# One transformer kernel on one core: chunk splits moved behind the tails, GpSimd's preparation of a mixer moved ahead of the gate's end, squares taken per tile, and half of the differential output turned at head 6

## The diff under test

- In ScalarE's and VectorE's programs the `take()` before the work of the mixer's tail now stands behind it, and the last of the four takes of the gate product stands between the two tiles of the gate mix. The tanh results of layer 1 go to another part of `work`.
- GpSimd loads and clears what layer i's mixer needs in a new function `prepare(i)`, which waits only for `x` ahead of the gate; before, it did so behind the gate mix, the squares and the column turn. The table `fox_cum` moves to another buffer, and the clearing of `fox_v` now comes last.
- The squares of `x` for the mixer's and the MLP's norm are called for each tile; those of a mixer directly behind the turn of each tile.
- The turn of the norm's scales into a row (`r_row`) is done with the second chunk of columns (n == 1) instead of the first, in the differential and the forgetting mixer.
- In the forgetting mixer VectorE takes two chunks before it splits the gate weights `fox_wf`, and two behind that, instead of all four behind.
- In the differential mixer the turns 0 and 1 of the output (heads 0 to 3) move from behind the loop over heads into its step `values(6)`, on all three engines, ahead of VectorE's `sub_norm(1)` of step 7.

The diff, with context lines cut:

```diff
--- before.py
+++ after.py
@@ -398,6 +398,7 @@
     ple_y = ctx_rows
+    ple_tanh = lambda i, t, ch: work[:, 8192 * (i == 1) + t * D + ch * 512:8192 * (i == 1) + t * D + ch * 512 + 512]
     LAST_SCORE = [("score", 0, 7, 1), ("score", 1, 15, 1), ("score", 2, 15), ("score", 3, 7, 1)]
@@ -422,7 +423,7 @@
     fox_p = [view(ctx_rows[:, :, :], a * 384, [[1, 384]]) for a in range(4)]
-    fox_cum = view(ctx_rows[:, :, :], 1536, [[SEQ, TT], [1, SEQ]])
+    fox_cum = cmp_bias[:, :].rearrange("p (t n) -> p t n", t=TT)
     fox_wf = work[:, 12032:12160].rearrange("p (k n) -> p k n", k=KT)
@@ -811,7 +812,7 @@
             step.then_inc(*mark("chunk_used", c))
-            if n == 0 and signal in ("qk_cols", "nsa_natural"):
+            if (n == 1 and signal == "qk_cols") or (n == 0 and signal == "nsa_natural"):
                 for t in range(TT):
@@ -883,8 +884,9 @@
                         freed[2 * t + h // 4] = ("da_normed", i, h // 4, t)
-
-            pipelined(KT, scores, None, None, turn, values)
+                if h == 6:
+                    turn_o(0)
+                    turn_o(1)
 
@@ -896,8 +898,7 @@
 
-            turn_o(0)
-            turn_o(1)
+            pipelined(KT, scores, None, None, turn, values)
             rows_product((slim_h, slim_l), 4, f"mix{i}", lambda n: ("o_lo", i, n), first_bank=4, end=False)
@@ -1273,11 +1274,10 @@
 
-        def rms_squares(key, x_key, r):
-            for t in range(TT):
-                for ch in range(2):
-                    w.wait_ge(*at("x", x_key, t, ch))
-                spare_square(x_rows[:, t, :], r[:, t:t + 1], (0, 1), D, "rms_square", key, t)
+        def rms_square(key, x_key, r, t):
+            for ch in range(2):
+                w.wait_ge(*at("x", x_key, t, ch))
+            spare_square(x_rows[:, t, :], r[:, t:t + 1], (0, 1), D, "rms_square", key, t)
 
@@ -1479,7 +1479,7 @@
             for n in range(8):
-                columns_product(i, n == 0)
+                columns_product(i, n == 1)
             lam = da_lam[a]
@@ -1670,9 +1670,9 @@
             turn_tile("mix0", column("n0_0"), 4, t, ("y", "mlp1", 1, 1), ("at_table",))
+            rms_square("mix0", "mlp1", layer_r[0], t)
         a = 0
         for i in range(4):
-            rms_squares(f"mix{i}", X_BEFORE[i], layer_r[i])
             y_first = 0
@@ -1684,27 +1684,31 @@
                 tail_squares(f"mix{i}", t, y_banks(t + y_first // 2), lambda ch: ("y", f"mix{i}", t, ch))
-            take()
             for t in range(TT):
...
                     act(half(ple_y[:, t, :], ch), bank(y_first + 2 * t + ch), ACT.Copy).then_inc(*mark("ple_y", i, t, ch))
-            rms_squares(f"mlp{i + 2}", f"mix{i}", mlp_r[i])
+            take()
+            for t in range(TT):
+                rms_square(f"mlp{i + 2}", f"mix{i}", mlp_r[i], t)
             mlp(f"mlp{i + 2}", ("x", f"mix{i}", 1, 1))
...
                 turn_tile(f"ple{i}", None, 4, t, ("y", f"mlp{i + 2}", 1, 1))
-            rows_product(KT // 2)
-            for t in range(TT):
+            rows_product(3)
+            for t in range(TT):
+                if t == 1:
+                    take()
                 for ch in range(2):
...
                     w.wait_ge(*at("x", f"mlp{i + 2}", t, ch))
-                    act(work[:, t * D + ch * 512:t * D + ch * 512 + 512], bank(2 * t + ch), ACT.Tanh, scale=0.5).then_inc(*mark("ple_tanh", i, t, ch))
+                    act(ple_tanh(i, t, ch), bank(2 * t + ch), ACT.Tanh, scale=0.5).then_inc(*mark("ple_tanh", i, t, ch))
             if i < 3:
...
                     turn_tile(f"mix{i + 1}", column(f"n0_{i + 1}"), 4, t, ("y", f"gate{i}", 1, 1))
+                    rms_square(f"mix{i + 1}", f"ple{i}", layer_r[i + 1], t)
 
@@ -2091,15 +2095,6 @@
 
-            def values(h):
-                if h in (4, 5):
-                    next(first_part)
-                if h == 7:
-                    for _ in sub_norm(1):
-                        pass
-
-            pipelined(KT, scores, mix, None, None, values)
-
             def turn_o(b):
@@ -2107,8 +2102,17 @@
 
-            turn_o(0)
-            turn_o(1)
+            def values(h):
+                if h in (4, 5):
+                    next(first_part)
+                if h == 6:
+                    turn_o(0)
+                    turn_o(1)
+                if h == 7:
+                    for _ in sub_norm(1):
+                        pass
+
+            pipelined(KT, scores, mix, None, None, values)
             take(2)
@@ -2129,11 +2133,12 @@
 
+            take(2)
             w.wait_ge(*at("at_wf"))
...
             e.tensor_tensor(fox_wf_l, fox_wf, fox_wf_h.bitcast(F32), subtract).then_inc(*mark("wf_split"))
-            take(4)
+            take(2)
             for n in range(3):
@@ -2325,14 +2330,16 @@
                 forgetting(i)
+            add_and_turn(f"mix{i}", 0, X_BEFORE[i], ("at_gain0", f"n1_{i}"), f"mlp{i + 2}", column(f"n2_{i}"), 4 - y_first, y_first)
             take()
-            add_and_turn(f"mix{i}", 0, X_BEFORE[i], ("at_gain0", f"n1_{i}"), f"mlp{i + 2}", column(f"n2_{i}"), 4 - y_first, y_first)
             mlp(f"mlp{i + 2}")
             add_and_turn(f"mlp{i + 2}", 1, f"mix{i}", ("at_gain1", f"n3_{i}"), f"ple{i}", None, 4)
-            take(KT // 2)
-            for t in range(TT):
+            take(3)
+            for t in range(TT):
+                if t == 1:
+                    take()
                 for ch in range(2):
-                    th, x = work[:, t * D + ch * 512:t * D + ch * 512 + 512], half(x_rows[:, t, :], ch)
+                    th, x = ple_tanh(i, t, ch), half(x_rows[:, t, :], ch)
                     w.wait_ge(*at("ple_tanh", i, t, ch))
@@ -2468,27 +2475,13 @@
 
-        a = 0
-        for i in range(4):
-            for t in range(TT):
-                for ch in range(2):
-                    w.wait_ge(*at("x", X_BEFORE[i], t, ch))
-            row_gain((f"n1_{i}",), 0, A["norm_g_2"][i, 1])
-            row_gain((f"n3_{i}",), 1, A["norm_g_2"][i, 3])
-            rms(f"mix{i}", layer_r[i])
-            w.wait_ge(*at("y", Y_BEFORE[i], 1, 1))
-            w.wait_ge(*at("cols", f"mix{i}", 3))
+        def prepare(i):
+            for t in range(TT):
+                w.wait_ge(*at("x", "mlp1" if i == 0 else f"mlp{i + 1}", t, 1))
             if i % 3 == 0:
-                load("at_lambda", (i,), lam_in, A["da_lambda_2"][a:a + 1].rearrange("a b c -> a (b c)").broadcast_to([P, 4 * HALF]))
-                load("at_subln", (i,), da_sub[a], A["da_subln_2"][a].rearrange("(p a) -> p a", a=1))
-                for part in range(2):
-                    if part:
-                        load_p(i)
-                    w.wait_ge(*at("da_sums", i, part))
-                    inverse_root(da_squares[a][part], P, 8, (f"da{i}.{part}",)).then_inc(*mark("root", f"da{i}.{part}"))
-                a += 1
+                load("at_lambda", (i,), lam_in, A["da_lambda_2"][i // 3:i // 3 + 1].rearrange("a b c -> a (b c)").broadcast_to([P, 4 * HALF]))
+                load("at_subln", (i,), da_sub[i // 3], A["da_subln_2"][i // 3].rearrange("(p a) -> p a", a=1))
             elif i == 1:
-                e.memset(nsa_v[:, :, :, :, :], 0.0).then_inc(*mark("v_zeros", i))
                 load("at_swap", (), swap, A["k_swap"])
@@ -2498,25 +2491,49 @@
                 load("at_wg", (), w_g, A["nsa_w_in_2"][0][:, 2560:2608].rearrange("(k p) n -> p k n", p=P))
-                e.memset(ctx_rows[:, 1, :], 0.0).then_inc(*mark("blk_zeros", 0))
-                w.wait_ge(*at("cmp_hidden", 0))
-                e.memset(ctx_rows[:, 1, :], 0.0).then_inc(*mark("blk_zeros", 1))
+                load("at_valid", (), valid[:, :], A["k_valid"].rearrange("p t a -> p (t a)"))
+                e.memset(nsa_v[:, :, :, :, :], 0.0).then_inc(*mark("v_zeros", i))
                 e.memset(cmp_bias[:, :], NEG8).then_inc(*mark("cmp_bias_zero"))
-                load("at_valid", (), valid[:, :], A["k_valid"].rearrange("p t a -> p (t a)"))
             else:
-                e.memset(fox_v[:, :, :, HALF:P], 0.0).then_inc(*mark("v_zeros", i))
                 load("at_wf", (), fox_wf, A["fox_w_in_2"][0][:, 3 * D:3 * D + 16].rearrange("(k p) n -> p k n", p=P))
...
                     for n, pad in enumerate((fox_q, fox_k)):
-                        w.wait_ge(*(at("pad_zeros", 2 * par + n - 1) if par + n else at("v_zeros", i)))
+                        if par + n:
+                            w.wait_ge(*at("pad_zeros", 2 * par + n - 1))
                         e.memset(pad[empty(par), par, :, :], 0.0).then_inc(*mark("pad_zeros", 2 * par + n))
...
                         e.memset(pad[rows, par, :, :], 1.0).then_inc(*mark("pad_ones", 2 * par + n))
+
+        a = 0
+        for i in range(4):
+            prepare(i)
+            for t in range(TT):
+                for ch in range(2):
+                    w.wait_ge(*at("x", X_BEFORE[i], t, ch))
+            row_gain((f"n1_{i}",), 0, A["norm_g_2"][i, 1])
+            row_gain((f"n3_{i}",), 1, A["norm_g_2"][i, 3])
```

(50 more changed lines are left out.)

## The program it belongs to

```python
# the part of the reference that the change touches: the second block, after a two-layer first block
# S = 256 tokens, D_MODEL = 1024, float32, batch 1
def second_block(x, p, rel_bias, norm_g, mlp_w1, mlp_w2, ple_w, ple_gate_w,
              da_w_in, da_lambda, da_subln, da_w_out,
              nsa_w_in, nsa_cmp_pe, nsa_cmp_w1, nsa_cmp_w2, nsa_w_out,
              fox_w_in, fox_b_f, fox_w_out):
    ia, ib, ic = 0, 0, 0
    for i in range(DEPTH_2):
        g = norm_g[i]
        h = rmsnorm(x, g[0])
        kind = i % N_MIXERS_2
        if kind == 0:
            lam_init = 0.8 - 0.6 * math.exp(-0.3 * i)
            y = diff_attention(h, da_w_in[ia], da_lambda[ia], da_subln[ia], da_w_out[ia], rel_bias, lam_init)
...
        elif kind == 1:
            y = nsa_attention(h, nsa_w_in[ib], nsa_cmp_pe[ib], nsa_cmp_w1[ib], nsa_cmp_w2[ib], nsa_w_out[ib], rel_bias)
...
        else:
            y = forgetting_attention(h, fox_w_in[ic], fox_b_f[ic], fox_w_out[ic])
...
        x = x + rmsnorm(y, g[1])
        y = sqrelu_mlp(rmsnorm(x, g[2]), mlp_w1[i], mlp_w2[i])
        x = x + rmsnorm(y, g[3])
        x = x + jax.nn.sigmoid(x @ ple_gate_w[i]) * (p[i] @ ple_w[i])
    return x

# end of diff_attention: 8 heads of 128, each normed, then the output product
    o = rmsnorm(o, subln_g) * (1.0 - lam_init)
    return o.reshape(B, S, D_MODEL) @ w_out
```

## The kernel as it stood

| | before |
|---|---|
| median of 3 runs (lowest to highest) | 2503.12 us (2496.38 to 2507.41) |
| profiled execution, its own time | 2508.4 us |
| its span in the profile, mean granted TensorE clock | 2506.6 us, 0.943 |
| TensorE matmul (PE) busy | 2273.7 us, 91% |
| VectorE (DVE) busy | 1351.4 us, 54% |
| ScalarE (ACT) busy | 1141.4 us, 46% |
| GpSimd (POOL) busy | 130.4 us, 5% |
| DMA | 375.18 MB, mean 150 GB/s |
| chain that ended last | PE 57%, DVE 5%, ACT 4%, issue 2%, DMA 1% |

### One profiled run, no edit

One profiled execution on the slowest core, in us unless ns is written; L12 is line 12 of the kernel. 1 busy time (PEld: TensorE's weight loads), 2 busy tenths in 40 slices (PEclk: granted clock), 3 DMA queues, 4 the chain that ended last, 5 costly groups with the idle time before them and its releaser, 6 DMA issues.

```text
span 2506.6 us, 30535 instructions
## 1 busy us (share of the span) xinstructions
PE 2273.7 (91%) x12760; PEld 1912.1 (76%) x12760; DVE 1351.4 (54%) x1866; ACT 1141.4 (46%) x1667; POOL 130.4 (5%) x246
## 2 busy tenths in 40 slices
PE   5669999998878999979998988999888999988998
PEld 1246878776647997859988977998777998867997
DVE  4464353454455554656455764555464555574554
ACT  4246352342654444445345464444444444444443
POOL 1010000000200000010001000000300000000000
PEclk7688999999899999979999999999998999979999
DMA  8743353452223555525555503554523555524553
GB/s 304 169 168 101 118 185 118 151 172 97 95 68 118 185 185 172 166 72 170 191 179 173 169 5 118 185 185 168 173 85 110 190 189 171 187 72 135 185 186 117
DMA packets 222995, 375.18 MB, mean 150 GB/s; under 512 B 6962, under 2 KB 145498, under 8 KB 222730
## 3 DMA queue, kind: packets, MB, share of 16 engines
q1 hardware_dynamic: 216970, 354.56, 43.4%
q0 software_dynamic: 5888, 18.67, 2.9%
HBM read 370.03 MB, written 3.15 MB: 149 GB/s over the span
## 4 chain that ended last, share of the span: by engine, by line
PE 57%; DVE 5%; ACT 4%; issue 2%; DMA 1%; POOL 0%; ACTq 0%; DVEq 0%; POOLq 0%
PE psum L465 56%; ACT hi L1200 1%; DVE raw_split L1720 1%; DVE work L2017 1%; PE psum L539 1%; ACT square_out L1459 1%; ACT square_out L1221 1%; ACT work L1459 0%; DVE work L2338 0%; ACT hcols_split L1273 0%; ACT work L1649 0%; DVE work L1734 0%; DMA raw<-in_fox_w_in 0%; DMA raw<-in_nsa_w_in 0%; DMA raw<-in_da_w_in 0%
## 5 line engine op out<-in xcount | busy, mean ns | idle before, releaser
L1720 DVE TENSOR_TENSOR raw_split<-raw,hi 128x2048 fp32r<-128x2048 f32 x337 | 766.7, 2290 | 522.5 <-ACT hi L1200 522.1
L1200 ACT ACTIVATE hi<-raw 128x2048 fp32r<-128x2048 f32 x337 | 638.6, 1910 | 411.8 <-PE psum L465 261.1
L465 PE MATMUL psum<-hcols_split,hi 128*128 128x256 f32 (+1 forms) x4128 | 812.6, 297 | 2.8 <-DVE hcols_split L1758 2.8
L465 PEld LDWEIGHTS psum<-hcols_split,hi 128*128 128x128 f32 x4128 | 663.1, 192 | 28.7 <-DVE hcols_split L1758 3.7
L465 PE MATMUL psum<-hcols_split,raw_split 128*128 128x256 f32 (+1 forms) x2064 | 611.1, 296 | 0.0
L465 PE MATMUL psum<-hi,work_split 128*128 128x512 f32 x1856 | 581.4, 392 | 0.0
L465 PEld LDWEIGHTS psum<-hi,work_split 128*128 128x128 f32 x1856 | 351.5, 189 | 72.9
L465 PEld LDWEIGHTS psum<-hcols_split,raw_split 128*128 128x128 f32 x2064 | 396.6, 192 | 9.6
L465 PE MATMUL psum<-raw_split,work_split 128*128 128x512 f32 x928 | 363.3, 391 | 0.0
L465 PE MATMUL psum<-hi,hcols_split 128*128 128x512 f32 (+1 forms) x1024 | 325.6, 397 | 41.1 <-DVE raw_split L1720 15.7
L465 PEld LDWEIGHTS psum<-hi,hcols_split 128*128 128x128 f32 x1024 | 200.1, 200 | 86.1 <-issue 29.3
(11 more groups left out here) (295 smaller groups left out, 1527.1 us busy)
## 6 DMA issues: line engine op xcount, KB each, us to landing
raw<-in_mlp_w SPq DMA_DIRECT2D x128, 1024.0 KB, 5.4
raw<-in_w_ada SPq DMA_DIRECT2D x48, 1024.0 KB, 5.4
raw<-in_w_mlp_in SPq DMA_DIRECT2D x32, 1024.0 KB, 5.6
raw<-in_w_mlp_out SPq DMA_DIRECT2D x32, 1024.0 KB, 5.1
raw<-in_da_w_in SPq DMA_DIRECT2D x24, 1024.0 KB, 5.3
raw<-in_ple_gate_w SPq DMA_DIRECT2D x16, 1024.0 KB, 5.0
raw<-in_fox_w_in SPq DMA_DIRECT2D x12, 1024.0 KB, 6.3
raw<-in_nsa_w_in SPq DMA_DIRECT2D x10, 1024.0 KB, 5.4
```

The source lines that it names most:

```text
L465: return e.matmul(out_, lhs, rhs, start=start, stop=stop, skip_group_check=True)
L1200: act(hi[c % HI_SLOTS][:, :], raw[c % RAW_SLOTS][:, :], ACT.Copy).then_inc(*mark("chunk_hi", c))
L1720: e.tensor_tensor(twin(r), r, h.bitcast(F32), subtract).then_inc(*mark("chunk_lo", c))
```

## Expected

The prediction took TensorE to bound the second block, idle only at joints between stages. Terms of 43 us, plus 8 us for the clock, minus about 7 us, left 44 us: 2459 us, range 2440 to 2478 us.

## Measured

Faster: a run takes 2.8% less time than it did.

The changed kernel takes 2431.23 us (median of 4 runs, 2430.15 to 2432.38) against 2503.43 us before (median of 4). The ratio is 0.9715, with a 95% interval from 0.9692 to 0.9737: 2.9% faster, 72 us. The profiled execution has a span of 2429.9 us, 76.7 us less than the one before.

The account below looks back on a forecast made before the run.

Parts of the forecast that it names:

- the term for the mixer's tails: Four mixer tails: without the chunk split in TensorE's 6.8 us wait, x comes 3.9 us sooner each time, 15.6 us.
- The reserve of 7 us for late splits: About 7 us set against the gains, for splits now late behind the tail and new waits at the same joints.
- The heads' end in the differential mixer: Two differential layers: turning at head 6 removes a 4.8 us wait and about 1.5 us of turning, 12.6 us in all.
- The gates: Three gates with a mixer behind: t = 0 done ahead of the split gives 1.7 us each, 5.1 us.
- The mixer starts: Forgetting layer: splits first and early gate-weight load save 6.4 us; sparse layer: the 3.2 us wait for scales goes.
- The clock: Shorter TensorE waits may give back 1 to 2 us each at some of nine places, an estimated 8 us.
- The forecast's strongest way to the other side: Late splits at ple product and MLP, weight chunks delayed by GpSimd's early loads: 2516 us; slower by over 0.5%: 0.02.

## Afterwards

### Why the prediction was right in direction and wrong in size

The forecast was 2459 us, from 2440 to 2478 us, with faster at 0.94. Faster was right; the measured 2431.23 us lies 9 us below the range. The gain was forecast as 44 us and is 72.

**The step that failed is the term for the mixer's tails: forecast 15.6 us, measured 36.7 us.** The reasoning saw TensorE idle for 6.8 us at each tail, found the split of a chunk in that gap, and credited 3.9 us, about the split's own length (1.90 us on ScalarE, then 2.29 us on VectorE). It had seen that the root was there early, but the price did not use it. The split did more than take its time. It needs a slot that the last output chunks give back only at the end of the product, and VectorE works strictly in order, so the whole tail of tile 0, which stood behind it, waited too. Its root was there at 2275.3 us, its tail began at 2283.57 us, and TensorE had gone idle at 2278.8 us. Once the tail stands first, tile 0's x is finished while TensorE still multiplies tile 1, and the full 6.8 us go, four times: 27.0 us. The other 9.7 us are clock: each of these waits ended with TensorE at the lower level, and the mean grant was 0.81 and 0.87 in these stretches before, 1.00 in all four after. The Trainium skill, "PSUM — Partial Sum Buffer", section "Engine vs sequencer instructions", calls VectorE's and ScalarE's queues "strict FIFO"; the timeline agrees, with 8.2 us between the root of tile 0 and the start of its tail.

Four runs settle this as the main cause, about half of the whole gain. With the split put back ahead of the tail the kernel took 2461.5 us instead of 2431.2, the waits of 6.8 us were all back and the tails 36.0 us longer. With the split moved behind the tail, and nothing else, the old kernel's time fell by 38 us. With ScalarE's part alone put back the changed kernel took 2434.3 us and had none of these waits, so it is VectorE's order that counts. And with the split placed between the tiles, so that tile 0 is not held but the split's full price is paid, the kernel took 2449.1 us, and the tails grew by 16.4 us, not by 36. The forecast's 15.6 us fits such a kernel, in which the split holds back the second tile alone, and not the one before. That the two numbers lie so close is in part chance: the wait was for another thing than expected, and in layer 3 0.9 us of the 4.1 us was longer matmul time.

**The reserve of 7 us for late splits was wrong.** No such wait came. From the first matmul of an MLP, the stage that takes the displaced splits, to the gate product behind it the two traces show 186.4 to 186.5 us in each of layers 0 to 2, before and after.

**The heads' end in the differential mixer: right.** Forecast 12.6 us for turning heads 0 to 3 before the norm of heads 4 to 7; the two stretches lost 11.8 us. With the turns put back the kernel took 2441.3 us, 10.1 more, and both stretches had their old length again.

**The gates: right in mechanism, half the size.** Forecast 5.1 us, measured 10.1. TensorE's idle time there fell by about 1.5 us each, as forecast; the rest is slow running behind the longer gaps in layers 0 and 1 (grant 0.89 and 0.94 before, 1.00 after). Layer 2's gate, at 1.00 in both, gained 1.8 us, which is the forecast's term. No run undid the gates alone; this rests on the two traces.

**The mixer starts: right in size, with one wrong reason.** The forgetting start gained 7.7 us (forecast 6.4 plus clock). The forecast gave it to the splits and the early load together. With GpSimd's preparation put back at its late place that start took the same 41.2 us, so the early load is not needed. What the trace points to is that VectorE now splits two chunks ahead of that load; no run moved these splits alone. The sparse start gained 4.9 us (forecast 3.2 plus clock). Putting the preparation back made it 62.2 us, longer than the 55.7 us of before, because the clearing that ScalarE waits for now comes behind all the loads; so the run does not give the preparation's worth at the old order.

**The clock, 8 us in the forecast, was set too low.** Of the gain in the tails, gates and two starts (59.4 us), 27.0 + 4.6 + 5.5 + 3.2 = 40.3 us is idle time that went and the remaining 19 us is TensorE running faster. The Trainium skill, "TensorE: Matmul & The Clock Gate", section "Terms", puts the penalty at the time below full clock, times the share of clock that is missing. In layer 3's tail a mean grant of 0.81 over 26.5 us means 10.1 us at the lower level, so an estimate by that page is 5.0 us; the trace gives 9.7 us for the whole difference, of which 6.8 are idle, so 2.9. The row of the stretch at the lower level in the kernel before shows why:

```profile
2281.30:2291.40 10.10, 5.83 (x18) 4.97 (x19) 9.40 (x17) 2.80 (x10) 0.00 (x0) 0.50 0.56 185
```

Of its 10.1 us TensorE was idle for 4.3 us, where the lower clock costs nothing, and worked for 5.8 us; half of that is the 2.9 us. The measured number decides.

The forecast's strongest way to the other side, every gain coming back as a wait on a split and 2516 us, did not come; it gave no working for a time above that of the kernel before.

### What to carry to other kernels

When work sits inside a wait of the critical engine, do not price it by its own duration alone: ask when it can start, what stands behind it in the same in-order queue, and since when that was ready. If what stands behind was ready before the wait began, moving the blocker may remove the whole wait. Then add the slow restart, which comes or goes with the wait: here a wait of 6.8 us cost 9.2 us on average, and filling it paid more than twice the length of the work that was moved (4.2 us).

### What the runs showed of the hardware that was not expected

A gap of 6.8 us was followed by slow running at every one of the eight tails that had it, 1.6 to 3.0 us each. In layer 3 of the kernel before, the grant was still 1.00 for the first 2.5 us of the gap, then 0.50 from 2281.3 to 2291.4 us. Shorter gaps did not always do the same. In the run with the split between the tiles, three gaps of 3.2 us together left the grant at 1.00 in layer 3's tail and in the 6 us behind it; in layer 1, gaps of 1.90, 0.28 and 0.16 us went with a mean grant of 0.92 in the tail and 0.70 in the 6 us behind it.

The heads of the sparse mixer ran with the same instructions in 124.0 us at a mean grant of 0.90 in the changed kernel and in 117.9 to 119.7 us at 0.96 to 0.97 in the seven other kernels. The difference lies mainly in one place, here in the changed kernel:

```profile
1410.00:1428.00 18.00, 18.00 (x58) 13.60 (x58) 11.44 (x65) 10.34 (x42) 0.00 (x0) 0.53 0.00 0
```

TensorE counts as busy in all of it, and the one gap just ahead of it, at 1407.6 us, was 0.62 us long. The kernel before also fell to the lower level in these heads, but for about 3.5 us at that place (mean grant 0.51). So 4 to 6 us came and went there with no cause that these runs show; it is why the run with the split put back was 30 us longer and not 36.
